# Column sums of w_ada taken several chunks later, and three of sixteen first chunks on TensorE

## The edit

For the first four blocks, slices 3, 7 and 11 of each sixteen are no longer added by VectorE: TensorE multiplies them with the column of c straight from the stage slot, each into 16 columns of PSUM of its own, and VectorE adds the terms with one reduction. TensorE's norm sum now stands behind the sums of block 0. ScalarE writes the full first operand (`sq1`) beside the rounded one, which VectorE did (`first_full`). `bounds` stands behind job kv. In the jobs, a block is summed at chunk 13 of its turn or behind chunk 2 of the next one; the last blocks of hg and dn1a are summed in the jobs behind them, qa uses its two accumulators by turn, and the steps of out begin at chunk 4.

```diff
+FIRST_PE = tuple(n * 16 + k for n in range(4) for k in (3, 7, 11))
+FIRST_DVE = tuple(n for n in range(64) if n not in FIRST_PE)
...
-            Job("out", 2, [...], spread(16)),
+            Job("out", 2, [...], spread(16, 1, 4)),
...
+        LATE = {"m1": "hg", "up1b": "dn1a"}
         def sum_at(j, b):
-            p = j.ada[DT * (b + 1) - 1] + 1
-            return p if p < j.n else None
+            return 13 if b < j.blocks - 1 else None
...
@@ sync: stage slots
-                if n >= STAGES:
-                    sp.wait_ge(stage_used, n - STAGES + 1)
+                before = n - STAGES
+                if before in FIRST_DVE:
+                    sp.wait_ge(stage_used, FIRST_DVE.index(before) + 1)
+                if before in FIRST_PE:
+                    sp.wait_ge(stage_summed, FIRST_PE.index(before) + 1)
...
@@ scalar: first_operand
-                    ins = nc.scalar.activation(X[:, t, 0:S], x1[:, t, :], ACT.Identity, scale=coef[:, 0, t:t + 1],
-                                               bias=mod[:, t:t + 1])
+                    for made in (X[:, t, 0:S], sq1[:, t, :]):
+                        ins = nc.scalar.activation(made, x1[:, t, :], ACT.Identity, scale=coef[:, 0, t:t + 1],
+                                                   bias=mod[:, t:t + 1])
...
@@ vector: gate_step, job
-                ck, acc = P_("c", kk, kk + 1), accs[b]
+                ck, acc = P_("c", kk, kk + 1), accs[i if j.name == "qa" else b]
...
-                        if j.ada and p == 1 and not is_first(i):
+                        if j.ada and p == 3 and (j.name == "hg" or not is_first(i)):
                             gate_result(j.m0 + j.blocks * i - 1)
+                        if j.name in LATE and p == 3 and is_first(i):
+                            gate_result(J[LATE[j.name]].m0 + J[LATE[j.name]].iters * J[LATE[j.name]].blocks - 1)
...
-                if j.ada:
+                if j.name == "out":
                     gate_result(j.m0 + j.iters * j.blocks - 1)
...
@@ vector: first_block, first_result, the order between
+                    if at not in FIRST_DVE:
+                        continue
...
-                nc.vector.tensor_tensor(mod[:, m * 8:m * 8 + 8], pss[:, 3, 496:512:2], P_("b_ada", m * 8, m * 8 + 8), ALU.add
+                terms = pss[:, 2 + n % 2, 0:16 * first_terms(n)].rearrange("p (j t z) -> p t j z", t=8, z=2)[:, :, :, 0]
+                here(nc.vector.tensor_reduce(coef[:, 2, 0:8], terms, AX.X, ALU.add))
+                nc.vector.tensor_tensor(mod[:, m * 8:m * 8 + 8], coef[:, 2, 0:8], P_("b_ada", m * 8, m * 8 + 8), ALU.add
...
-            first_block(1, {4: lambda: first_scale(0), 6: unit_x, 10: bounds})
+            first_block(1, {4: lambda: first_scale(0), 8: unit_x})
...
-            first_block(2, {4: lambda: first_shift(1), 6: lambda: first_full(0), 7: lambda: first_low(0),
-                            9: lambda: first_full(1), 10: lambda: first_low(1), 12: splits[0], 14: splits[1]})
+            first_block(2, {4: lambda: first_shift(1), 8: lambda: first_low(0), 10: lambda: first_low(1), 13: splits[0],
+                            15: splits[1]})
...
@@ tensor: job
-                        if j.ada and p == 0 and not is_first(i):
-                            gate_block(i - 1, j.blocks - 1)
+                        if j.ada and p == 2 and (j.name == "hg" or not is_first(i)):
+                            gate_block(j, i - 1, j.blocks - 1)
+                        if j.name in LATE and p == 2 and is_first(i):
+                            gate_block(J[LATE[j.name]], J[LATE[j.name]].iters - 1, J[LATE[j.name]].blocks - 1)
...
@@ tensor: the first blocks
+            def first_terms_of(n, ats):
+                for at in ats:
+                    pe.wait_ge(staged[at % STAGES], 16 * (at // STAGES + 1))
+                    j = FIRST_PE.index(at) - sum(b // DT < n for b in FIRST_PE)
+                    c2 = par[:, PAR["c"][0] + at % DT:PAR["c"][0] + at % DT + 2]
+                    for t in range(8):
+                        o = 16 * j + 2 * t
+                        ins = mm(pss[:, 2 + n % 2, o:o + 2], stage[at % STAGES][:, t * P:(t + 1) * P], c2)
+                    ins.then_inc(stage_summed, 1)
...
+            first_ada(0)
             norm_sum(sq1)
-            for n in range(3):
+            for n in (1, 2):
                 first_ada(n)
+            pe.wait_ge(ada_out, 2)
+            first_terms_of(3, first_own(3)[:1])
```

More of the change, by code:

```diff
@@ L280, in two_block_kernel @@
         staged = [sem(f"staged{n}") for n in range(STAGES)]
-        stage_used, mod_ready = sem("stage_used"), sem("mod_ready")
+        stage_used, stage_summed, mod_ready = sem("stage_used"), sem("stage_summed"), sem("mod_ready")
         dve_chain = sem("dve_chain")
@@ L307, in two_block_kernel, with spread @@
         GATE_A, GATE_H = NP1 * P, NP1 * P + D
-        def spread(n, blocks=1):
-            return [1 + k * (n - 1) // (DT * blocks) for k in range(DT * blocks)]
+        def spread(n, blocks=1, first=1):
+            return [first + k * (n - first) // (DT * blocks) for k in range(DT * blocks)]
         def hg_spread():
@@ L322, in two_block_kernel @@
             Job("wh", 4, [wide(w_hgrn, 0, 8, 0, 2 * CW), wide(w_hgrn, 0, 8, CW, 2 * CW)]),
-            Job("out", 2, [wide(w_out, 0, DT, n * CW, 4 * CW) for n in range(4)], spread(16)),
+            Job("out", 2, [wide(w_out, 0, DT, n * CW, 4 * CW) for n in range(4)], spread(16, 1, 4)),
             Job("up1a", 12, [wide(w_ffn_in, 0, DT, 0, CW), wide(w_ffn_in, 0, DT, HID, CW)]),
@@ L376, in ahead, with first_terms @@
             return (j.next, 0, q - j.n) if j.next is not None else None
+        def first_terms(n):
+            return 1 + sum(at // DT == n for at in FIRST_PE)
         def half_slot(j, q):
@@ L1022, in gate_step @@
                 s, b, kk = k % j.ring, k // DT, k % DT
-                ck, acc = P_("c", kk, kk + 1), accs[b]
+                ck, acc = P_("c", kk, kk + 1), accs[i if j.name == "qa" else b]
                 if kk >= 1:
                     dve.wait_ge(gate_used, j.a0 + i * len(j.ada) + k)
+                elif j.name == "qa":
+                    dve.wait_ge(ada_mm, j.m0)
                 else:
-                    dve.wait_ge(ada_mm, j.m0 if is_first(i) else j.m0 + j.blocks * (i - 1) + b + 1)
+                    dve.wait_ge(ada_mm, j.m0 - (j.name == "hg") if is_first(i) else j.m0 + j.blocks * (i - 1) + b + 1)
                 dve.wait_ge(gate_in[s], 16 * (j.gate_before[s] + k // j.ring + 1) + i * (16 * len(j.ada) // j.ring))
@@ L1118, in first_block @@
                     if k >= 1:
-                        dve.wait_ge(stage_used, at)
+                        dve.wait_ge(stage_used, FIRST_DVE.index(at))
                     dve.wait_ge(staged[s], 16 * (at // STAGES + 1))
@@ L1132, in first_result @@
                 dve.wait_ge(ada_mm, n + 1)
-                nc.vector.tensor_tensor(mod[:, m * 8:m * 8 + 8], pss[:, 3, 496:512:2], P_("b_ada", m * 8, m * 8 + 8), ALU.add
+                dve.wait_ge(stage_summed, sum(at < (n + 1) * DT for at in FIRST_PE))
+                terms = pss[:, 2 + n % 2, 0:16 * first_terms(n)].rearrange("p (j t z) -> p t j z", t=8, z=2)[:, :, :, 0]
+                here(nc.vector.tensor_reduce(coef[:, 2, 0:8], terms, AX.X, ALU.add))
+                nc.vector.tensor_tensor(mod[:, m * 8:m * 8 + 8], coef[:, 2, 0:8], P_("b_ada", m * 8, m * 8 + 8), ALU.add
                                         ).then_inc(ada_out, 1)
@@ L1146, in first_shift @@
                 dve.sem_inc(mod_ready, 1)
[L1148 to L1152, removed]
             def first_low(q):
@@ L1211, in _ @@
             first_shift(3)
-            first_full(2)
             first_low(2)
@@ L1215, in _ @@
                 split_first(3)
-            first_full(3)
             first_low(3)
@@ L1223, in _ @@
                 job(J["kv"], lambda i, g: proj[:, KA:KA + 2, :])
+                bounds()
                 def side(i, p, final):
@@ L1446, in _ @@
                 job(J["dn1a"], to_y(8, 4))
+                job(J["up1b"], lambda i, g: (t_g, t_u)[g][:, :, :], swiglu(J["up1b"], 20, 28), None, True)
                 dve.wait_ge(ada_out, J["dn1a"].m0 + 4)
                 here(nc.vector.tensor_tensor(coef[:, 3, :], M(5), P_("g_post_ffn"), ALU.mult))
-                job(J["up1b"], lambda i, g: (t_g, t_u)[g][:, :, :], swiglu(J["up1b"], 20, 28))
                 job(J["dn1b"], lambda i, g: t_g[:, :, :], add_y(J["dn1b"], y))
@@ L1582, in turn, with gate_block @@
                             side(i, p)
-                        if j.ada and p == 0 and not is_first(i):
-                            gate_block(i - 1, j.blocks - 1)
+                        if j.ada and p == 2 and (j.name == "hg" or not is_first(i)):
+                            gate_block(j, i - 1, j.blocks - 1)
+                        if j.name in LATE and p == 2 and is_first(i):
+                            gate_block(J[LATE[j.name]], J[LATE[j.name]].iters - 1, J[LATE[j.name]].blocks - 1)
```

(42 more changed lines are left out.)

## The computation

```python
mod = (c @ w_ada + b_ada)                       # c: 2048, w_ada: 2048 x 12288
shift1, scale1, gate1, shift2, scale2, gate2 = split(mod, 6)
h = rmsnorm(x, g_pre_mix) * (1.0 + scale1) + shift1
proj = h @ w_in                                 # q_a, k_a, v_a, q_h, f_h, i_h, g_h, gates
...                                             # attention, hgrn2, w_out
x = x + gate1 * rmsnorm(y, g_post_mix)
h = rmsnorm(x, g_pre_ffn) * (1.0 + scale2) + shift2
...                                             # w_ffn_in, silu, w_ffn_out, then block 2
```

## Where the time went without the edit

| what | value |
|---|---|
| median of three runs | 2877.6 us |
| profiled execution's own time | 2877.33 us |
| its span | 2875.6 us |
| TensorE busy (matmul) | 2622.3 us, 91% |
| VectorE busy | 1814.7 us, 63% |
| ScalarE busy | 1303.7 us, 45% |
| chain that ended last | TensorE 76%, VectorE 13%, ScalarE 5%, issue 5% |
| mean DMA rate | 191 GB/s |

### One profiled run, no edit

How to read it: one execution, slowest core, us unless ns; L and a number is a source line. 1 busy time by engine, 2 the same in 40 slices (tenths; PEclk the granted TensorE clock), 3 DMA queues, 4 the chain that set the end, 5 groups by cost and what they waited for, 6 DMA issues and landing times.

```text
span 2875.6 us, 41746 instructions
## 1 busy us (share of the span) xinstructions
PE 2622.3 (91%) x14842; PEld 2256.4 (78%) x14842; DVE 1814.7 (63%) x2190; ACT 1303.7 (45%) x1638; POOL 22.3 (1%) x32
## 2 busy tenths in 40 slices
PE   2489887999898899999999997998979999999998
PEld 2477776888787788888888886877868888888887
DVE  7867777676676655577555545444556665467664
ACT  1234444555543444443444444454445554455542
POOL 0000000000000000000000000001000000000000
PEclk7699898999999899999999998998989999999999
DMA  9787774544486365688566553652535565555654
GB/s 378 263 276 235 248 248 146 161 141 145 132 263 220 105 188 182 189 286 299 176 183 189 186 173 96 189 161 84 188 109 184 186 193 187 186 183 182 193 188 139
DMA packets 491937, 550.61 MB, mean 191 GB/s; under 512 B 18776, under 2 KB 448864, under 8 KB 491840
## 3 DMA queue, kind: packets, MB, share of 16 engines
q1 hardware_dynamic: 489840, 542.10, 59.0%
q0 software_dynamic: 2000, 7.22, 0.8%
HBM read 547.14 MB, written 2.11 MB: 191 GB/s over the span
## 4 chain that ended last, share of the span: by engine, by line
PE 76%; DVE 13%; ACT 5%; issue 5%; DMA 1%; SPq 1%; DVEq 0%; ACTq 0%; POOL 0%
PE psg L1549 70%; PE pss L1549 5%; DVE first_acc L1125 2%; ACT w_hi L639 2%; DVE w_lo L1051 2%; DVE gate_acc_mix L1032 1%; DVE sq L1086 1%; DVE X L1091 1%; DVE sq L1083 0%; DVE x_res L1405 0%; SPq L503 0%; ACT X L681 0%; DMA stage<-in_w_ada 0%; DVE proj L1017 0%; DMA raw<-in_w_in 0%
## 5 line engine op out<-in xcount | busy, mean ns | idle before, releaser
L1549 PE MATMUL psg<-X,w_hi 128*128 128x512 f32 x4768 | 1718.9, 406 | 43.3 <-issue 25.4
L1051 DVE TENSOR_TENSOR w_lo<-raw,w_hi 128x1024 fp32r<-128x1024 f32 x832 | 1008.0, 1226 | 802.7 <-ACT w_hi L639 793.3
L1549 PE MATMUL psg<-X,w_lo 128*128 128x256 f32 x4768 | 1331.7, 284 | 0.0
L639 ACT ACTIVATE w_hi<-raw 128x1024 fp32r<-128x1024 f32 x832 | 867.4, 1056 | 932.6 <-PE psg L1549 903.8
L1549 PEld LDWEIGHTS psg<-X,w_hi 128*128 128x128 f32 x4768 | 907.5, 192 | 260.8 <-issue 34.3
L1549 PEld LDWEIGHTS psg<-X,w_lo 128*128 128x128 f32 x4768 | 920.6, 193 | 13.9 <-issue 0.7
L1549 PE MATMUL psg<-hid,w_hi 128*128 128x512 f32 x1408 | 492.3, 394 | 0.0
L1549 PE MATMUL psg<-hid,w_lo 128*128 128x256 f32 x1408 | 388.1, 279 | 0.0
L1549 PEld LDWEIGHTS psg<-hid,w_hi 128*128 128x128 f32 x1408 | 262.1, 188 | 60.1
L1549 PEld LDWEIGHTS psg<-hid,w_lo 128*128 128x128 f32 x1408 | 264.3, 188 | 2.9
L624 ACT ACTIVATE half<-psg 128x512 f32<-128x512 f32 x205 | 118.9, 580 | 10.1 <-PE psg L1549 10.1
(11 more groups left out here) (281 smaller groups left out, 1566.9 us busy)
## 6 DMA issues: line engine op xcount, KB each, us to landing
raw<-in_w_in SPq DMA_DIRECT2D x212, 512.0 KB, 4.1
raw<-in_w_ffn_in SPq DMA_DIRECT2D x176, 512.0 KB, 3.7
raw<-in_w_up SPq DMA_DIRECT2D x176, 512.0 KB, 4.7
raw<-in_w_ffn_out SPq DMA_DIRECT2D x88, 512.0 KB, 4.7
raw<-in_w_down SPq DMA_DIRECT2D x88, 512.0 KB, 4.6
gate_w_mix<-in_w_ada SPq DMA_DIRECT2D x160, 256.0 KB, 4.6
stage<-in_w_ada SPq DMA_DIRECT2D x64, 512.0 KB, 8.6
raw<-in_w_out SPq DMA_DIRECT2D x64, 512.0 KB, 4.2
```

The lines of the kernel that those rows point to most:

```text
L639: nc.scalar.activation(w_hi[:, half_slot(j, p), :, :], raw[:, slot_of(j, p), :, :], ACT.Copy).then_inc(hi_ready, 1)
L1051: nc.vector.tensor_tensor(w_lo[:, hs, :, :], raw[:, slot_of(j, p), :, :], w_hi[:, hs, :, :].bitcast(F32), ALU.subtract).then_inc(raw_used, 1)
L1549: return nc.tensor.matmul(out_, l, r_, start=start, stop=stop)
```

## Measured

Run time went down by 1.1%.

The changed kernel takes 2849.22 us (median of four runs, 2846.32 to 2851.02); the kernel before, on the same chip, 2880.28 us (the three runs behind the 2877.6 us and a fourth). The ratio is 0.9888, 95% interval 0.9873 to 0.9902: 31 us less. The time lies in the predicted range, 7 us above the predicted one.

A forecast was written before the change was run, and what follows sets the result against it. Two stretches were taken to matter: the opening, with VectorE on w_ada and DMA near full rate, and qa and hg, where TensorE waits for column sums. 2877.6 - 9 - 26 = about 2842 us, range 2822 to 2864.

The forecast's parts named there:

- 9 from the opening: Opening: net 9 us of the 33.1 us that TensorE waits for first_acc would be saved.
- 26 from the jobs: Jobs: 26 us saved of 43 us of TensorE waits for gate_acc_mix and gate_acc_out, clock included.
- the waits for gate_acc_mix: Jobs: TensorE waits 39.2 us in ten places; summing chunks later takes these waits off the path.
- the nine slices that count: Opening: nine of twelve chunks leaving VectorE lie where DMA alone no longer sets the pace; about 12 us saved.
- 4 for operands and bounds moved out of the way: Opening: full operands ahead of the end and the bounds add about 4 us of saving.
- 5 for the norm sum: Opening: norm sum behind block 0's sums runs partly at half clock; VectorE stands some 5 us before scaling x.
- 2 for the tail: Opening's tail: ScalarE makes eight operands where it made four in 2.08 us, adding 2 us.
- DMA leaves little below 100 us: Opening: DMA, at nearly full rate, was said to leave little to gain below 100 us.
- waits for w_lo or probs: Jobs, 160 to 330 us: VectorE is busy 121.75 of 170 us, so part of the gain returns as these waits.
- The clock: Jobs: chunks behind waits run at half clock, granted clock below full from 160 to 330 us; included in 26 us.
- The slower side: Whole kernel: the case of ending slower, chance 0.04; its strongest way would give 2886 us.
- The rival: qa, hg: VectorE's steps set the pace, waits change name; DMA idles in the opening; 2886 us; slower's chance 0.04.

## Looking back

### Why the prediction was right in its total and wrong in where the gain lies

**The total.** Forecast were 35 us, 9 from the opening and 26 from the jobs; measured were 31. Run alone, the opening part took 10.4 us off and the job part 23.8 (by the ratios 7 and 20). Both terms were sized well, the first by its mechanism, the second in part by luck: it was counted mostly on waits that gave little, and other places made up for them.

**The main cause.** About a third of the gain is the earlier end of the opening, and between a third and a half of it comes from two sums that no longer stand between two jobs: with only the last sums of hg and dn1a moved into the next job the kernel took 2866.03 us instead of 2880.46, and the stretches at the two ends were 6.1 us shorter each. The lines of before, at hg's end (TensorE twice, VectorE) and at dn1a's, and the one line that is left of them in the kernel after:

```profile
474.50 1.05 PE L1549 MATMUL pss<-ones,gate_acc_mix 128*128 128x2 f32 x8 [3.92 <-DVE gate_acc_mix L1032]
480.40 0.77 PE L1549 MATMUL psg<-X,w_hi 128*128 128x512 f32 x1 [4.85 <-issue]
...
480.15 0.15 DVE L1038 TENSOR_TENSOR mod<-pss,par 128x4 f32<-128x4 f32 x1
...
1374.58 1.87 PE L1549 MATMUL pss<-ones,gate_acc_dn 128*128 128x2 f32 x8 [3.13 <-DVE gate_acc_dn L1032]
```

```profile
462.54 0.80 PE L1561 MATMUL psg<-X,w_hi 128*128 128x512 f32 x1 [4.51 <-DVE attn_x L1358]
```

At the end of hg TensorE had waited 3.92 us for VectorE's last step and, after the sum, 4.85 us more: VectorE read the sum at 480.15 us, behind 5 us of its products for the next job, and TensorE went on at 480.40. These 4.85 us stand in the profile as issue, so the forecast, which went by the waits for gate_acc_mix, had not counted them. After the change one wait of 4.51 us is left there, for attn_x, and 5.2 us were gained.

At the end of dn1a TensorE had waited 3.13 us, and nothing is left of it. Behind each of these waits the next chunk ran at a lowered clock: the granted clock was 0.63 in the 14 us at hg's end and 0.77 in the 15 us at dn1a's, the waits included. At dn1a's end this came back with the wait: the sum takes 0.95 us instead of 1.87, and 6.1 us were gained where the wait itself was half of that. At hg's end it did not: behind the wait for attn_x a pair of matmuls still takes 0.64 us, as before, where it takes 0.35 at full clock.

The remaining third is spread: 2 us in qa and hg, 5.8 from m1 into dn1a, where three shorter waits for gate_acc_dn with 2.6 us are gone, and 1.6 in the rest; no run here takes these apart, and other traces of the same code differ by 2 to 4 us in each.

**The opening.** The forecast was 12 us for the nine slices that count, 4 for operands and bounds moved out of the way, less 5 for the norm sum and 2 for the tail. VectorE's last slice ended at 103.3 instead of 116.2 us, 12.9 earlier where 11 were forecast, and job kv's product came 10.5 us earlier where 9 were:

```profile
91.45 11.86 DVE L1141 SCALAR_TENSOR_TENSOR first_acc<-stage,par,first_acc 128x1024 f32<-128x1024 f32 x9
```

The tail grew as forecast: from the last slice to kv's product it is 19.8 us instead of 17.4, as VectorE waits 4.17 us for ScalarE's second operand where it waited 0.73. The mis-sized term is the norm sum behind block 0. It was to run partly at half clock and hold VectorE for 5 us; it held it for 1.85, and took no longer at its new place (9.80 us) than at the old one (9.90). That three of the twelve slices give nothing is borne out: the sum of block 0 starts only 0.3 us earlier, and VectorE's idle time for w_ada slices, all of it in the first 31 us, rose from 10.5 to 14.8 us. That DMA leaves little below 100 us fits, as its share from 80 to 92 us rose from 0.83 to 1.02, but no run tests it.

**The step that failed: the waits in qa and hg.** The forecast counted most of its 26 us from ten waits with 39.2 us for gate_acc_mix, and expected only part back as waits for w_lo or probs. Nine of them, 35.3 us, stood in these two jobs' turns. They went, and the turns together became 2 us shorter; with the other traces of the same code it is 2 to 7 us. Two things took their place. One is the wait for probs, 13.9 us in four turns, which had been named: as long as TensorE stood at the sum, VectorE used the time to finish probs. The other had not been thought of: by moving the read of a block's sum to VectorE's fourth chunk of the next turn, the change made the scores of that turn, which use the same bank of PSUM, wait for it, 11.4 us in four stops for mod, and the scores and some of the matmuls behind them then ran at half clock for a part of the time. With that sum and its read one chunk earlier the kernel took 2837.71 instead of 2849.22 us and the four turns 275.7 instead of 287.0; in the second turn the stop of 2.3 us vanished and the scores took 5.6 instead of 8.1 us. So the late read had eaten about 11 us of what the waits could give. The wait for w_lo that was also named stayed below 1 us. With the eight steps between scores and probs moved to other chunks the wait for probs fell to 0.8 us, so it was VectorE's order of work and not its total that made it; the time did not fall (2839.49 us), and the stop ahead of the scores was back.

**The clock.** The forecast lumped it into its 26 us. The granted clock from 160 to 330 us is 0.89 in both kernels, though TensorE's idle time there fell from 21.3 to 15.6 us: in qa and hg the clock gave nothing back. "TensorE: Matmul & The Clock Gate" of the Trainium skill says in its section on the clock gate, "What's actually happening", that the array's default is half clock and that activity releases it. The windows of this case agree: 1.00 over the scores without a stop ahead of them, 0.64 and 0.52 with one of 2.3 and 2.6 us.

**The slower side.** The rival was that waits only change their name. In qa and hg it held for the larger part (35.3 us of waits gone, 2 to 7 us gained), but the ends of the jobs and the opening did not depend on it, and DMA did not go idle in the opening (share 1.03 from 66 to 80 us in both kernels). The last 1.6 us of the lead came where the code is nearly the same; no run here isolates them, and runs of one kernel differ by 5 us or more.

### What to carry to other kernels

A wait that recurs in a loop is not worth its length: look at what the waiting engine would meet next if it came earlier (here probs, 3.7 us later), and at what else waits for the thing that is moved (here the scores, for the bank of the sum). A wait between two stages pays in full, and brings the clock back as well, only where nothing else stands right behind it: at dn1a's end 3.13 us of wait gave 6.1 us, while at hg's end 8.8 us of stops gave 5.2, as a wait of 4.5 us for attn_x stood behind them. When a result is moved later, check its first reader and every later user of the buffer that it is read from, and move it just far enough.

### What the runs showed of the hardware

A stop of 2.3 us of TensorE cost more than its length: the 25 short matmuls of the scores behind it took 8.1 us instead of 5.6, so the stop cost 4.8 us in all, before the next chunk is counted. A much shorter one did so too: in the last turn of hg TensorE stopped for 0.76 us; the same matmuls kept their length for the first 3.6 us, the rest were slow, and together they took 7.1 us; without a stop, in the kernel before and in the one with the earlier sum, they took 5.7.

The granted clock in the opening cannot be taken at its word. From 36 to 50 us it reads 0.50 before and 1.00 after, but the sixteen two-column matmuls that begin at 36 us take 3.55 us in the one and 3.58 in the other. In the kernel after, 48 matmuls of this shape right behind the norm sum took 7.90 us, 2.63 for sixteen, so the 3.58 us were slow ones in spite of the reading.
